# Compression stage of a hybrid decoder layer: prompt blocks copied from on-chip rows instead of stored and read back, sample pages turned in two halves, a state copy and the page table moved one stage earlier

## What was changed

The position term is loaded into a tile of its own (32 x 128) and transposed on TensorE with the other small transposes. VectorE copies the prompt's blocks into `xX` from `kvT`, where the projected rows lie transposed already, and the position term from PSUM; the read-back from the output and the 32 transposes of 17 rows are gone. TensorE awaits two loads (`w1`, `w2`) ahead of the 17-column matmuls, which keep their place. The gathered pages have one semaphore per pair of gathers, and the 16 rounds of 512 columns become 32 rounds of 256 columns: the first 16 use the first two gathers, the others the last two. The page table is loaded, and the window state copied, in the RWKV stage.

```diff
--- before.py
+++ after.py
@@ -95,6 +95,8 @@
         G["zD"] = keep(zctx, "zD", [128, 6, NTOK])
         with ExitStack() as c:
             block_front(nc, io, G, c, sem, sbt)
+        G["pt4"] = keep(zctx, "pt4", [128, 4], I32)
+        G["pt_in"], G["win_out"] = sem("pt_in"), sem("win_out")
         with ExitStack() as c:
             block_rwkv(nc, io, G, c, sem, sbt)
         G["rowsV"] = keep(zctx, "rowsV", [128, 4, NT, 128])
@@ -491,6 +493,10 @@
                 sp.dma_start(Sst[32 * h:32 * h + 32, 0:1024],
                              io["state_rwkv"][0, :, h].rearrange("s (q v) k -> s q (v k)", q=4)).then_inc(s_in, 16)
             sp.dma_start(io["out17"][0, :, 0, :], io["state_conv"][0, :, 1, :]).then_inc(st_out, 16)
+            sp.dma_start(io["out14"][0, :, 0:511], io["state_nsa_win"][0, :, 1:512]).then_inc(G["win_out"], 16)
+            for t in range(4):
+                sp.dma_start(G["pt4"][:, t:t + 1], bass.AP(io["page_table"].tensor, 32 * t, [[1, 32], [0, 4], [1, 1]]))\
+                    .then_inc(G["pt_in"], 16)
             sp.wait_ge(row_ok, 1)
             sp.dma_start(io["out3"][0], zrow[0:1, :]).then_inc(st_out, 16)
             sp.dma_start(io["out11"][0], zrow[1:9, :]).then_inc(st_out, 16)
@@ -1033,22 +1039,24 @@
     ps, ident = G["ps"], G["ident"]
     vlink, alink, plink = G["vlink"], G["alink"], G["plink"]
     kvT, kI, gl, rowsV, kcT, vcR, gateR, wiR = (G[n] for n in ("kvT", "kI", "gl", "rowsV", "kcT", "vcR", "gateR", "wiR"))
-    blk = sbt(ctx, "blk", [128, 5, 4096])
+    blk = sbt(ctx, "blk", [128, 4, 4096])
+    pe32 = sbt(ctx, "pe32", [32, 128])
     w1 = sbt(ctx, "w1", [128, 2, 16, 128])
     w2 = sbt(ctx, "w2", [128, 2, HD])
-    pt4 = sbt(ctx, "pt4", [128, 4], I32)
+    pt4, pt_in = G["pt4"], G["pt_in"]
     idx = G["blk_idx"]
     sub = sbt(ctx, "sub", [128, 1], F32)
     ptf = sbt(ctx, "ptf", [128, 4], F32)
     sq = sbt(ctx, "sq", [128, 4, 32], F32)
-    xT = sbt(ctx, "xT", [128, 2, 2, NBLK])
+    xT = sbt(ctx, "xT", [128, 2, 2, NBLK // 2])
     xX = sbt(ctx, "xX", [128, 2, 16, NX - NBLK])
     hid = sbt(ctx, "hid", [128, 2, NX - 1])
     pebias = sbt(ctx, "pebias", [128, 2])
     kiR = sbt(ctx, "kiR", [128, NT + 1, 36])
     glR = sbt(ctx, "glR", [128, NT + 1, 12])
     dec4 = sbt(ctx, "dec4", [DEC, 4, 128])
-    w_in_, pt_in, idx_ok, blk_in, cmp_st, row_out = (sem(n) for n in ("cw_in", "pt_in", "idx_ok", "blk_in", "cmp_st", "row_out"))
+    w_in_, pe_in, idx_ok, row_out = (sem(n) for n in ("cw_in", "pe_in", "idx_ok", "row_out"))
+    blk_in = [sem("blk_in0"), sem("blk_in1")]
     r_mm, r_ev, t_mm, h_mm, g_ok, o_mm = (sem(n) for n in ("r_mm", "r_ev", "ct_mm", "ch_mm", "cg_ok", "co_mm"))
     tv_ev, ta_ev, x_ev = sem("ct_ev_v"), sem("ct_ev_a"), sem("cx_ev")
     OUTS = (4, 5, 6, 7)
@@ -1057,32 +1065,21 @@
         @block.sync
         def _(sp):
 
-            for t in range(4):
-                sp.dma_start(pt4[:, t:t + 1], bass.AP(io["page_table"].tensor, 32 * t, [[1, 32], [0, 4], [1, 1]]))\
-                    .then_inc(pt_in, 16)
+            sp.dma_start(pe32[:], io["nsa_pe"][0].rearrange("j c d -> j (c d)")).then_inc(pe_in, 16)
             sp.dma_start(w1[:], io["nsa_w1"][0].rearrange("c (j p) h -> p c j h", p=128)).then_inc(w_in_, 16)
             sp.dma_start(w2[:], io["nsa_w2"][0].rearrange("c h d -> h c d")).then_inc(w_in_, 16)
-            sp.dma_start(blk[16:17, 4, :], io["nsa_pe"].rearrange("a j c d -> a (j c d)")).then_inc(w_in_, 16)
-            n = 0
             for c in range(4):
                 sp.wait_ge(r_ev, c + 1)
-                s = cmp_st if c == 0 else row_out
-                n += c != 0
                 sp.dma_start(io[f"out{OUTS[c]}"][0, 0].rearrange("(t p) a d -> p t (a d)", p=128),
-                             rowsV[:, c]).then_inc(s, 16)
-            sp.wait_ge(cmp_st, 16)
-            sp.dma_start(blk[0:NB_P, 4, :], io["out4"][0, 0].rearrange("(n j) a d -> n (j a d)", n=NB_P))\
-                .then_inc(w_in_, 16)
+                             rowsV[:, c]).then_inc(row_out, 16)
             sp.wait_ge(r_ev, 5)
-
-            sp.dma_start(io["out14"][0, :, 0:511], io["state_nsa_win"][0, :, 1:512]).then_inc(row_out, 16)
-            n += 1
             for c, o in ((0, 12), (1, 13), (3, 15)):
                 sp.dma_start(io[f"out{o}"][0].rearrange("s b a d -> s (b a d)"), dec4[:, c]).then_inc(row_out, 16)
             sp.dma_start(io["out14"][0, :, 511].rearrange("s a d -> s (a d)"), dec4[:, 2]).then_inc(row_out, 16)
             sp.dma_start(io["out8"][0, 0].rearrange("(t p) d -> p t d", p=128), kiR[:, 0:NT, 0:32]).then_inc(row_out, 16)
             sp.dma_start(io["out16"][0, :, 0], kiR[0:DEC, NT, 0:32]).then_inc(row_out, 16)
-            sp.wait_ge(row_out, 16 * (n + 6))
+            sp.wait_ge(row_out, 16 * 10)
+            sp.wait_ge(G["win_out"], 16)
 
         @block.gpsimd
         def _(pool):
@@ -1090,7 +1087,7 @@
             pool.wait_ge(idx_ok, 1)
             for t in range(4):
                 g.indirect_dma_start(blk[:, t, :], None, io["cache_nsa_cmp"][0].rearrange("n (s j) a d -> (n s) (j a d)", s=4),
-                                     bass.IndirectOffsetOnAxis(ap=idx[:, t:t + 1], axis=0)).then_inc(blk_in, 16)
+                                     bass.IndirectOffsetOnAxis(ap=idx[:, t:t + 1], axis=0)).then_inc(blk_in[t // 2], 16)
             build_prompt_constants(nc, pool, G)
 
         @block.vector
@@ -1105,6 +1102,10 @@
             L(v.tensor_scalar(ptf[:], ptf[:], 4.0, sub[:], ALU.mult, ALU.add))
             L(v.tensor_copy(idx[:], ptf[:]))
             v.sem_inc(idx_ok, 1)
+            for c in range(2):
+                for q in range(2):
+                    L(v.tensor_copy(xX[64 * q:64 * q + 64, c, :, 0:NB_P],
+                                    kvT[64 * c:64 * c + 64, 0, 0:SEQ].rearrange("p (n j q) -> p q j n", j=16, q=2)[:, q]))
             for c in range(4):
                 v.wait_ge(r_mm, c + 1)
                 v.tensor_copy(rowsV[:, c].rearrange("p t n -> p (t n)"), ps[:, c % 4, :]).then_inc(r_ev, 1)
@@ -1117,19 +1118,18 @@
             L(v.tensor_copy(wiR[:, 0:NT], kiR[:, 0:NT, 32:36]))
             L(v.tensor_copy(wiR[0:DEC, NT], kiR[0:DEC, NT, 32:36]))
             v.sem_inc(r_ev, 1)
-            v.wait_ge(t_mm, 1)
             for c in range(2):
                 for q in range(2):
-                    L(v.tensor_copy(xX[64 * q:64 * q + 64, c].rearrange("p j n -> p (j n)"),
-                                    ps[64 * c:64 * c + 64, q, 0:16 * (NX - NBLK)]))
+                    L(v.tensor_copy(xX[64 * q:64 * q + 64, c, :, NB_P],
+                                    ps[64 * c:64 * c + 64, 5, 256:288].rearrange("p (j q) -> p q j", q=2)[:, q]))
             v.sem_inc(x_ev, 1)
-            for n in range(16):
-                v.wait_ge(t_mm, n + 2)
+            for n in range(32):
+                v.wait_ge(t_mm, n + 1)
                 if n >= 2:
                     v.wait_ge(h_mm, n)
-                b = 2 * (n % 2)
-                v.tensor_copy(xT[0:64, n % 2, 0], ps[0:64, b, :]).then_inc(tv_ev, 1)
-                v.tensor_copy(xT[64:128, n % 2, 1], ps[64:128, b + 1, :]).then_inc(tv_ev, 1)
+                b = n % 2
+                v.tensor_copy(xT[0:64, b, 0], ps[0:64, 2 * b, 0:256]).then_inc(tv_ev, 1)
+                v.tensor_copy(xT[64:128, b, 1], ps[64:128, 2 * b + 1, 0:256]).then_inc(tv_ev, 1)
             v.wait_ge(h_mm, 1)
             for c in range(2):
                 L(v.tensor_copy(pebias[:, c:c + 1], ps[:, 6 + c, NB_P:NB_P + 1]))
@@ -1142,14 +1142,14 @@
 
         @block.scalar
         def _(act):
-            for n in range(16):
-                act.wait_ge(t_mm, n + 2)
+            for n in range(32):
+                act.wait_ge(t_mm, n + 1)
                 if n >= 2:
                     act.wait_ge(h_mm, n)
-                b = 2 * (n % 2)
-                nc.scalar.activation(xT[0:64, n % 2, 1], ps[64:128, b, :], ACT.Copy).then_inc(ta_ev, 1)
-                nc.scalar.activation(xT[64:128, n % 2, 0], ps[0:64, b + 1, :], ACT.Copy).then_inc(ta_ev, 1)
-            act.wait_ge(h_mm, 17)
+                b = n % 2
+                nc.scalar.activation(xT[0:64, b, 1], ps[64:128, 2 * b, 0:256], ACT.Copy).then_inc(ta_ev, 1)
+                nc.scalar.activation(xT[64:128, b, 0], ps[0:64, 2 * b + 1, 0:256], ACT.Copy).then_inc(ta_ev, 1)
+            act.wait_ge(h_mm, 33)
             act.wait_ge(g_ok, 1)
             for c in range(2):
                 alink(act, nc.scalar.activation(hid[:, c, 0:NBLK], ps[:, 4 + c, :],
@@ -1175,41 +1175,40 @@
             for t in range(NT + 1):
                 w = 128 if t < NT else DEC
                 m = pe.transpose(ps[0:w, 5, 192 + t * 12:204 + t * 12], gl[:, t * 128:t * 128 + w], ident[0:12, 0:12])
+            pe.wait_ge(pe_in, 16)
+            m = pe.transpose(ps[:, 5, 256:288], pe32[:], ident[0:32, 0:32])
             m.then_inc(r_mm, 1)
-            pe.wait_ge(r_ev, 5)
-            pe.wait_ge(w_in_, 64)
+            pe.wait_ge(w_in_, 32)
 
```

(20 more changed lines are left out.)

## What the kernel has to compute

```python
def _nsa_compress(rows, lp):
    b, l = rows.shape[:2]
    nc = l // NSA_CMP_BLOCK
    blk = rows[:, :nc * NSA_CMP_BLOCK].astype(jnp.float32).reshape(b, nc, NSA_CMP_BLOCK, 2, HEAD_DIM) + lp['nsa_pe']
    flat = jnp.swapaxes(blk, 2, 3).reshape(b, nc, 2, NSA_CMP_BLOCK * HEAD_DIM)
    hid = jax.nn.gelu(jnp.einsum('bnci,cih->bnch', flat, lp['nsa_w1']))
    return jnp.einsum('bnch,chd->bncd', hid, lp['nsa_w2'])
...
    kvc = _nsa_compress(kv_c, lp)
...
    past_c = c_nsa_cmp[page_table].reshape(b, n_past, 2, HEAD_DIM)
    kvc = _nsa_compress(jnp.concatenate([past_c, kv_c.astype(past_c.dtype)], axis=1), lp)
...
kvw = jnp.concatenate([s_win, kv_w.astype(s_win.dtype)], axis=1)
```

## Where the time went without the edit

| what | value |
|---|---|
| median of 3 runs | 2473.3 us |
| the profiled execution's own time | 2475.57 us |
| its span in the profile | 2473.9 us |
| mean granted TensorE clock | 0.807 of full speed |
| TensorE busy (share of span) | 1899.8 us (77%) |
| VectorE busy | 984.8 us (40%) |
| ScalarE busy | 322.0 us (13%) |
| GpSimd busy | 257.9 us (10%) |
| compression stage, on the timeline | about 481 to 590 us |
| granted clock in 526 to 540 us, 546 to 566 us | 0.50, 1.00 |
| DMA traffic in 496 to 511 us | 420 to 425 GB/s |
| DMA traffic in 460 to 481 us | 0 GB/s |

### Its profile

The page is one execution under the profiler, slowest core; times in us unless marked ns, Lnnn a source line. Parts: engine busy times, 40 slices in busy tenths (PEclk is TensorE's granted clock), DMA queues, the critical chain, the costliest instruction groups (busy, mean ns, idle before and its releaser), DMA issues. The chain is left out here.

```text
span 2473.9 us, 53804 instructions
## 1 busy us (share of the span) xinstructions
PE 1899.8 (77%) x21662; PEld 1288.7 (52%) x21663; DVE 984.8 (40%) x2139; ACT 322.0 (13%) x754; POOL 257.9 (10%) x441
## 2 busy tenths in 40 slices
PE   4998268358888688745748998798898999999651
PEld 4886168244444577742435554454555655555320
DVE  3001855514667397934632222222222222222128
ACT  1000111014222110100101111111111111111000
POOL 0001000031000300000001111111111111111030
PEclk9999579567555555857859999898999999999875
DMA  9621000144100011208129999999999478997982
GB/s 314 230 86 31 4 6 1 42 188 177 61 0 1 1 37 41 97 3 307 52 114 412 412 412 413 414 368 412 412 410 402 171 315 321 413 412 311 415 318 92
DMA packets 132740, 533.73 MB, mean 216 GB/s; under 512 B 20300, under 2 KB 36705, under 8 KB 98131
## 3 DMA queue, kind: packets, MB, share of 16 engines
q1 hardware_dynamic: 111116, 475.18, 48.7%
q0 software_dynamic: 19952, 56.76, 6.0%
q10 hardware_dynamic: 1600, 0.79, 0.1%
HBM read 509.59 MB, written 25.08 MB: 216 GB/s over the span
## 5 line engine op out<-in xcount | busy, mean ns | idle before, releaser
L2431 PE MATMUL ps<-wgu,xTm 128*32 128x256 f32 x10112 | 612.3, 394 | 72.8 <-DMA wgu<-in_moe_wgu 71.6
L2431 PEld LDWEIGHTS ps<-wgu,xTm 128*32 128x32 f32 x10112 | 377.1, 113 | 266.8 <-issue 125.6
L2453 PE MATMUL ps<-wd,aT 128*32 128x256 f32 x5056 | 305.6, 382 | 16.0 <-DMA wd<-in_moe_wd 11.9
L2529 DVE TENSOR_TENSOR hx<-ps,biasT 128x256 f32<-128x256 f32 x158 | 67.1, 425 | 604.5 <-PE ps L2444 604.5
L2453 PEld LDWEIGHTS ps<-wd,aT 128*32 128x32 f32 x5056 | 163.0, 109 | 133.7 <-issue 65.0
L314 PE MATMUL ps<-hT,w_ring 128*128 128x260 f32 (+2 forms) x768 | 172.8, 386 | 2.0 <-DVE hT L356 2.0
L314 PEld LDWEIGHTS ps<-hT,w_ring 128*128 128x128 f32 (+2 forms) x768 | 140.6, 184 | 32.2 <-issue 4.8
L2499 ACT ACTIVATE gs<-ps 128x256 f32<-128x256 f32 x158 | 60.7, 384 | 639.1 <-PE ps L2431 639.1
L2549 DVE COPY orow<-ps 128x256 f32 x79 | 33.5, 425 | 199.0 <-PE ps L2453 199.0
L2387 POOL COPY gidx<-rowtok 128x1 int32 (+1 forms) x79 | 14.5, 183 | 855.5 <-PE ps L2418 855.5
L2383 POOL DMA_INDIRECT xg<-h_dram,gidx x79 | 79.7, 1009 | 64.6 <-POOL gidx L2387 64.6
(11 more groups left out here) (554 smaller groups left out, 2308.9 us busy)
## 6 DMA issues: line engine op xcount, KB each, us to landing
wgu<-in_moe_wgu SPq DMA_DIRECT2D x128, 2048.0 KB
wd<-in_moe_wd SPq DMA_DIRECT2D x64, 2048.0 KB
ada_ring<-in_w_ada SPq DMA_DIRECT2D x12, 2048.0 KB, 12.0
w_ring<-in_w_in SPq DMA_DIRECT2D x10, 1024.0 KB, 5.3
outbuf<-orow POOLq DMA_DIRECT2D x79, 128.0 KB, 8.6
outbuf<-zD SPq DMA_DIRECT2D x8, 512.0 KB
w_out_s<-in_w_out SPq DMA_DIRECT2D x2, 2048.0 KB, 10.2
xh<-in_x_prompt SPq DMA_DIRECT2D x1, 2048.0 KB
```

The costliest lines, as they stand in the source:

```text
L2431: m = pe.matmul(ps[32 * c:32 * c + 32, p, 0:256].rearrange("r (s n) -> r s n", s=2), xT[:, t, 32 * q:32 * q + 32], wgu[b][:, 2 * q + t, :, ...
L2453: m = pe.matmul(ps[32 * c:32 * c + 32, 6, 0:256], aT[:, k, :], wd[b][:, k, 256 * c:256 * c + 256], start=(k == 0), stop=(k == KD - 1))
L2529: TT(h, ps[:, 2 + p, 0:256].rearrange("p (a n) -> p a n", a=8), b, ALU.add).then_inc(t_rd, 1)
```

## Expected

The prediction took TensorE's row of the 17-column product and the rounds to bound the compression stage: 15 us saved by an earlier start minus 3 us for half rounds gave 12 us less, 2461 us, range 2444 to 2468.

## Measured

Change in run time: -0.48%.

The changed kernel took 2461.82 us (median of five runs, 2460.48 to 2466.17) against 2475.76 us for the kernel before (median of five runs, 2473.27 to 2477.16). The ratio is 0.9952, with a 95% interval of 0.9942 to 0.9963: faster by 9 to 14 us. The spans of the two profiled executions are 2473.9 and 2463.1 us, 10.8 us apart.

What follows compares the result with a forecast made beforehand.

Steps and rivals of the forecast that it cites:

- What the stage ends on: Compression stage: TensorE's row of the 17-column product, then the rounds, sets the end; what the stage saves should reach the end.
- When the product starts: Compression stage: the 17-column product starts near 511, when the rest of w1 lands as the gathers end, 15 us earlier.
- That the gathers hold up the loads: Compression stage: w1, going out almost together with the page gathers, lands only as they end, near 511.
- low bound: If w1 is not held up, the product starts by 495 to 500, gaining 23 to 28 us; range starts at 2444.
- That small pieces fare badly beside large ones: DMA in the compression stage: w1's 512-byte pieces fare badly beside the gathers' 16 KB pieces.
- The row that the prediction took as its proof: Profile row cited for small pieces faring badly: a 256 KB store took 24.3 us to land while the gathers ran.
- The early page table: Compression stage: with the page table at hand, the gathers go out about 6 us earlier, near 483.
- The half rounds: TensorE's rounds over the pages: a half round takes about 1.3 to 1.4 us against 2.59 full; 32 add 3 us.
- The rival that the shorter rounds would not cover their evictions: Rounds: transposes, evictions and products run one after another, 2.1 us per half round, 26 us more, 2484 us; slower: chance 0.04.
- The window copy: Window state copy, moved to where DMA is idle and not binding before: worth nothing.
- The sum: Whole kernel: 15 us from the earlier product start minus 3 us for half-sized rounds, 12 us less, 2461 us.

## Afterwards

### Why the prediction was right, and where it was off

The main cause of the gain, about 12 us of 2475, is that the prompt's blocks no longer travel through memory. Before, TensorE's 17-column product waited for a store, a read-back, 32 transposes and four copies. With only these put back into the changed kernel it took 2473.51 us, 0.9989 of the kernel before (0.9979 to 0.9998), where the changed kernel took 0.9952 (0.9942 to 0.9963); the product started at 522.51 instead of 512.61.

The two times differ by 11.7 us, some four fifths of the gain. Everything else in the change together, the early page table, the moved window copy and the half rounds, is worth about 0.1%, measured with the read-back in place.

**What the stage ends on.** The prediction said that TensorE sets the end of the compression stage and that what the stage saves reaches the end. It holds: the stage ended 11.5 us earlier and the span was 10.8 us shorter.

**When the product starts.** The prediction said that `w1`, the product's 2 MB of weights, would be held up by the gathers and land as they end, near 511, and that the product would start then, 15 us earlier. The start came 13.8 us earlier, at 512.6, but the step was half right. `w1` landed at 507.5, and the last 5 us were for `w2`, 64 KB of weights that the product does not read and that raise the semaphore it awaits. With `w2` on another semaphore the wait for the weights fell from 25.65 to 20.97 us. The prediction had not named `w2`. That the start fell so near the forecast is in part luck: `w2` landed at 512.6 and the last gather near 512.4, but with the page table loaded in the compression stage again `w2` landed at 509.8 and the product started then, 4.4 us before the last gather was in.

**That the gathers hold up the loads.** Shown: with the four page gathers held until `w1` and `w2` had landed, `w1` took 9.9 us instead of 25.2, the product started at 492.65, and the kernel took 2444.37 us, 0.9864 of the kernel before. The prediction's low bound, the case in which `w1` is not held up, was 2444.

**That small pieces fare badly beside large ones.** Shown for `w1`: in pieces of 8 KB instead of 512 bytes it landed in 11.1 us instead of 25.2, with the gathers beside it. In 492 to 507 us of the changed kernel the gathers' queue and that of `w1` moved 385 packets each, but 5.52 MB against 0.61; `w1` went in packets of 2 KB there, and of 8 KB in the run with large pieces. Not all of the difference comes from the gathers: in 484 to 487 us, ahead of their packets, 0.83 MB moved against 1.16 with large pieces. The row that the prediction took as its proof, a store of 256 KB that landed in 24.3 us, was weaker than it was taken for: that store was issued on SyncE's queue behind `w1` and `w2`, so its 24.3 us may hold part of their transfer too.

**The early page table.** The prediction let the gathers go out 6 us earlier and so end earlier. They did go out at 483.15, and the last one landed near 512.4, but by itself that gave nothing. With the page table loaded in the compression stage again, and counted from the stage's start, the gathers went out 5.5 us later and the product started 1.0 us sooner: `w1`, issued 2.8 us ahead of the gathers instead of 0.9, landed in 16.2 us instead of 25.2, and `w2` held the product to 509.8. The kernel took 2461.2 us, which the times do not part from 2461.82.

**The half rounds.** The prediction charged 3 us, out of a row whose mean mixes three shapes of matmul. From the product's start to the activation behind the rounds the cost was 1.7 us. A half round takes 1.31 us and a full one took 2.59, so the steady rounds cost next to nothing. They bring nothing either in this kernel: the last gather was in 13.9 us before the first round, so no round could start earlier for awaiting two gathers only. With the gathers held back until the weights had landed the halves did serve: the rounds began 10 us before the last gather was in. The rival that the shorter rounds would not cover their evictions did not come true: VectorE's evictions take 0.42 us each and ScalarE's 0.38, two in a row on each, and TensorE was busy for all of 546 to 566.

**The window copy.** The prediction put its move at nothing, and no run tests it by itself. Where it moved to, DMA carried 48 GB/s in 245 to 250 us and 2 GB/s in 250 to 260 before the change, and 167 and 152 GB/s after it. The compression stage began at 481.4 before and after, so the copy in the RWKV stage shows no cost there.

**The sum.** 15 - 3 = 12 us were predicted; 13.8 - 1.7 - 0.6 = 11.5 us are read from the traces, and the medians lie 13.9 us apart. The two predicted terms were 1.2 and 1.3 us too large and cancelled, which is luck; the 0.6 us behind the activation were not predicted. There TensorE's last products of the stage took 1.96 us against 1.41 before: the clock granted to it fell from 1.00 of full speed in 574.9 to 575.1 to 0.50 in 575.3 to 576.7, where it was 1.00 before (585.8 to 588.2 there). TensorE had stood idle for 2.75 us ahead of its last products, where it was 2.16 before. The idle stretch alone does not account for the fall: with the gathers held back it was 2.75 us too, and the same products took 1.40 us at a clock of 1.00.

### What to carry to other kernels

Read for each wait which load ends it, and not only which engine: here a change that took a round trip through memory away ran into the next load in line, and of the wait for that the last 5 us were for a tile that shared a semaphore and was not needed yet. A load in small pieces that the next product needs should land before a bulk gather is let go: holding the gathers back 10 us let `w1` land in 9.9 us instead of 25.2, and made the kernel 17 us faster than the change as it stood (2444.37 against 2461.82 us). Issuing a transfer earlier gained nothing here, where it held up the load that was waited for: with the gathers sent out earlier `w1` took 25.2 us instead of 16.2, and the kernel's time moved by less than the runs scatter (2461.82 against 2461.2 us).

### What was not expected of the hardware

The spread of one load's landing: the same 2 MB in pieces of 512 bytes took 9.9 us with the gathers held back, 16.2 us with a lead of 2.8 us over the gathers, and 25.2 us with a lead of 0.9 us. And 64 KB behind it (`w2`, in pieces of 256 bytes) still took 5 to 10 us more while the gathers ran: it landed 5.1 us after `w1` with the early page table, 9.6 us after it with the late one, and 9.6 us after `w1` in large pieces.
